# Weights used as they land in plain float32, with even and odd blocks in two halves of TensorE's columns

## What was changed

The split and its tiles are gone, and so are the high and low parts of the activations. A matmul reads the weight slot itself in float32. For the stages other than v and pool the activations have 64 columns; even blocks write partitions 0 to 63 of the bank and odd blocks 64 to 127, and the same fold adds the two halves. The weight slots go from 8 to 15, and a slot is free when TensorE has finished its unit. The gathers have 3 slots of their own, so 18 in all. Evacuations and the work that follows a group stand one to two units earlier in each engine's program. GpSimd has no work between its first squares and the gathers; VectorE makes the attention output in one instruction for each four tiles.

```diff
-RAW = 8
-SPLIT = 3
-ZSLOTS = 4
+RAW = 15
+ZSLOTS = 3
 SLOTS = ZSLOTS + RAW
-TAIL = 6
+TAIL = 4
...
             def load_unit(u):
                 if u >= RAW:
-
-                    sp.wait_ge(lod_ok, u - RAW + 1)
-                    sp.wait_ge(lop_ok, u - RAW + 1)
+                    sp.wait_ge(unit_done, u - RAW + 1)
...
-                if ZSLOTS <= n < SLOTS:
-
-                    u = last_unit(n - ZSLOTS)
-                    pool.wait_ge(lod_ok, u + 1)
-                    pool.wait_ge(lop_ok, u + 1)
+                elif n < SLOTS:
+
+                    pool.wait_ge(unit_done, N_UNITS - RAW + n - ZSLOTS + 1)
...
-            def split(u):
-                act.wait_ge(w_landed[u % RAW], 16 * (u // RAW + 1))
-                if u >= SPLIT:
-                    act.wait_ge(unit_done, u - SPLIT + 1)
-                act.activation(w_hi[:, u % SPLIT], w_raw[:, u % RAW], ACT.Copy).then_inc(hi_ok, 1)
...
-            def low(u):
-                d = dve_tiles(u)
-                dve.wait_ge(hi_ok, u + 1)
-                dve.tensor_tensor(w_lo[:, u % SPLIT, 0:d], w_raw[:, u % RAW, 0:d], w_hi[:, u % SPLIT, 0:d].bitcast(F32),
-                                  ALU.subtract).then_inc(lod_ok, 1)
...
+                pe.wait_ge(w_landed[s], 16 * (u // RAW + 1))
                 for n in range(BLOCK):
-                    if n == 0:
-                        pe.wait_ge(lod_ok, u + 1)
-                    if n == dve_tiles(u):
-                        pe.wait_ge(lop_ok, u + 1)
                     k = BLOCK * j + n
-                    first, end = j == 0 and n == 0, last and n == BLOCK - 1
-                    wh, wl = w_hi[:, s, n], w_lo[:, s, n]
+                    w = w_raw[:, s, n]
                     if name in ("v", "pool"):
-                        pe.matmul(bank[:, :], xa[:, k, 1], wh, start=first, stop=False)
-                        pe.matmul(bank[:, :], xa[:, k, 0], wh, start=False, stop=False)
-                        ins = pe.matmul(bank[:, :], xa[:, k, 0], wl, start=False, stop=end)
+                        ins = pe.matmul(bank[:, :], xg[:, k], w, start=j == 0 and n == 0, stop=last and n == BLOCK - 1)
                         continue
-                    if name == "val":
-                        a = z[:, k, g].rearrange("p s t -> p (s t)")
+                    if name == "u":
+                        a = xg[:, k, TOK:WIN]
+                    elif name == "key":
+                        a = op[0][:, BLOCK * (g // 4) + n]
+                    elif name == "val":
+                        a = z[:, k, g]
+                    elif name == "query":
+                        a = hgd[:, k, 0]
                     else:
-                        a = op[0 if name in ("out", "key", "query") else 1][:, BLOCK * (g // 4) + n if name == "key" else k]
-                        a = a.rearrange("p s t -> p (s t)")
-                    pe.matmul(bank[:, :], a, wh, start=first, stop=False)
-                    ins = pe.matmul(bank[:, :], a, wl, start=False, stop=end)
+                        a = op[0 if name == "out" else 1][:, k]
+
+                    half = slice(n % 2 * TOK, n % 2 * TOK + TOK)
+                    ins = pe.matmul(bank[half, :], a, w, start=j == 0 and n < 2, stop=last and n >= 2)
                 ins.then_inc(unit_done, 1)
...
-                if u == L_O + 7:
...
+                if u == L_O + 2:
                     dve.wait_ge(sq_ps, 8)
                     mean(rst[:, R_N3:R_N3 + 1], ps_s[:, 3:4], D)
...
                 for i in range(2):
-                    if u == L_QY[i] + 5:
+                    if u == L_QY[i] + 2:
                         best_keys(i)
-                    if u == L_QY[i] + 6:
                         best_pairs(i)
-                    if u == L_QY[i] + 7:
                         expert_numbers(i)
```

More of the change, by code:

```diff
@@ new lines, in hybrid_block @@
+    xg = at("xg", [P, KT, WIN], F32, r_a)
+    x_fm = at("x_fm", [P, KT, WIN], F32, r_a + 8 * KB)
+    x_sq = at("x_sq", [P, KT, WIN], F32, r_a + 16 * KB)
+    v_tm = at("v_tm", [P, DA], F32, r_a + 24 * KB)
+    xp = at("xp", [P, DA], F32, r_a + 28 * KB)
+    poolw = at("poolw", [P, NA, 256], F32, r_a + 32 * KB)
+    sguw = at("sguw", [P, NA, TOK], F32, r_a + 40 * KB)
+    sgub = at("sgub", [P, NA, TOK], F32, r_a + 42 * KB)
+    bands = at("bands", [P, 4, TOK], F32, r_a + 44 * KB)
+    u_fm = at("u_fm", [P, NA, TOK], F32, r_a + 46 * KB)
@@ new lines, in hybrid_block @@
+    mixed = at("mixed", [P, NA, TOK], F32, r_a + 48 * KB)
+    y_pool = at("y_pool", [P, NA, TOK], F32, r_a + 50 * KB)
+    yb = at("yb", [P, NA, TOK], F32, r_a + 52 * KB)
+    memt = at("memt", [P, MT, D], F32, r_a)
+    z = at("z", [P, KT, XH, TOK], F32, r_a + 16 * KB)
+    t_fm = at("t_fm", [P, KT, 2, TOK], F32, r_a + 32 * KB)
+    mem_sq = at("mem_sq", [P, D], F32, r_a + 40 * KB)
+    r_spread = at("r_spread", [P, MT, P], F32, r_a + 48 * KB)
+    memf = at("memf", [P, KT, M], F32, r_a + 56 * KB)
@@ L121, in hybrid_block @@
+    n3 = at("n3", [P, D], F32, r_a)
+    out_sq = at("out_sq", [P, D], F32, r_a)
+    gfin = at("gfin", [P, D], F32, r_a + 8 * KB)
+    z_slots = [at(f"z_slot{n}", [P, D], F32, r_a + off * KB) for n, off in enumerate((16, 24, 48))]
+    hgd = at("hgd", [P, KT, 2, TOK], F32, r_a + 32 * KB)
+    keyf = at("keyf", [P, 2 * PH, NK], F32, r_a + 56 * KB)
+    acc = at("acc", [P, D], F32, r_a + 64 * KB)
     raw_slots = at("raw_slots", [P, RAW, D], F32, r_raw)
-    slot = [z_slots[:, n] for n in range(ZSLOTS)] + [raw_slots[:, n] for n in range(RAW)]
@@ L133, in hybrid_block @@
[L133 to L140, removed]
+    slot = [t[:, :] for t in z_slots] + [raw_slots[:, n] for n in range(RAW)]
+    r_top = r_a + 40 * KB
     s_w = at("s_w", [P, 2, NK], F32, r_top)
@@ L309, in gather @@
                                         ).then_inc(rows_in[n % SLOTS], 16)
[L311 to L330, removed]
+            for c in range(4):
+                c4 = slice(4 * c, 4 * c + 4)
+                pool.wait_ge(x_in[c], 16)
+                pool.tensor_tensor(x_sq[:, c4], x_fm[:, c4], x_fm[:, c4], ALU.mult).then_inc(xsq_ok, 1)
+            pool.tensor_copy(h[:, :, :], x_fm[:, :, TOK:WIN]).then_inc(h_init, 1)
+            for n in range(2 * TILES):
                 gather(n)
@@ L370, in operand @@
                 four = slice(BLOCK * g, BLOCK * g + BLOCK)
+                act.wait_ge(t_ok, e - FOLD0 + 1)
                 src = ps_t[e % 2][:, 0:BLOCK * TOK].rearrange("p (k t) -> p k t", t=TOK)
[L372 to L375, removed]
-                else:
-                    act.wait_ge(t_ok, e - FOLD0 + 1)
-                dst = op[1] if name in ("out", "val") else op[0]
-                act.activation(dst[:, four, 0], src, ACT.Copy).then_inc(op_hi, 1)
+                if name == "q":
+                    act.activation(op[0][:, four], src, ACT.Copy).then_inc(q_ok, 1)
+                else:
+                    act.activation(op[1][:, four], src, ACT.Copy).then_inc(val_ok, 1)
             def queries(i, e):
@@ L435, in _ @@
             for u in range(N_UNITS + TAIL):
[L436 to L442, removed]
-                if u == 5:
+                if u == 3:
                     root(1, rst[:, R_WIN:R_WIN + 1])
-                if u == 11:
+                if u in ENDS:
+                    evacuate(ENDS[u])
+                if u == 8:
                     root(2, ln_st[:, 13:14])
-                if u == FIRST["out"] + 23:
-                    root(3, rst[:, R_N2:R_N2 + 1])
-                if u == L_MEM + 10:
-                    root(4, mst[:, :])
-                for m in range(MT):
-                    if u == L_MEM + 5 + 4 * m:
-                        act.wait_ge(memt_ok, 4 * m + 4)
-                        if m == 0:
-                            act.wait_ge(mix_lo, 2)
-                        else:
-                            act.wait_ge(msq_ok, 1)
-                        act.activation(mem_sq[:, :], memt[:, m], ACT.Square, accum_out=mst[:, m:m + 1]).then_inc(msq_ok, 1)
-                if u == L_O + 8:
-                    root(5, rst[:, R_N3:R_N3 + 1])
-                if u - 2 in ENDS:
-                    evacuate(ENDS[u - 2])
-                if u - 3 in ENDS:
-                    e = ENDS[u - 3]
+                if u - 1 in ENDS:
+                    e = ENDS[u - 1]
+                    if GROUPS[e][0] == "u":
+                        gelu_u(GROUPS[e][1])
                     if GROUPS[e][0] in ("q", "val"):
@@ L469, in _ @@
                         queries(GROUPS[e][1], e)
-                if u - 4 in ENDS and GROUPS[ENDS[u - 4]][0] in ("out", "o"):
-                    operand(ENDS[u - 4])
-                if u - 5 in ENDS and GROUPS[ENDS[u - 5]][0] == "query":
-                    query_scores(GROUPS[ENDS[u - 5]][1])
-                if u == 20:
+                if u == FIRST["out"] + 18:
+                    root(3, rst[:, R_N2:R_N2 + 1])
+                if u == 16:
                     act.wait_ge(band_ps, 1)
@@ L477, in _ @@
```

(138 more changed lines are left out.)

149 lines of the change are left out of this document (39 added, 110 removed).

## The program it belongs to

```python
def layer(x, mem):                                  # x (512, 2048), mem (256, 2048), all float32
    n = rmsnorm(x, g_mix)
    u, v, xp = gelu(n @ w_in[:, :1024]), gelu(n @ w_in[:, 1024:2048]), n @ w_in[:, 2048:]
    ya = spatial_gating_unit(u, v, ln_g, ln_b, w_s, b_s)
    yb = multiscale_pool(xp, pool_w, pool_scale)
    h = x + concat(ya, yb) @ w_out                  # 2048 x 2048
    q = rmsnorm(h, g_xattn) @ w_q                   # four heads of 512
    k, v = split(rmsnorm(mem, g_mem) @ w_kv)        # 2048 x 4096
    h = h + softmax(q k^T / sqrt(512)) v @ w_o
    n = rmsnorm(h, g_peer)
    s = (n @ w_query) against sub_keys              # 8 heads x 2 halves x 128 keys
    idx, gates = top16 of the sums of two top16s    # 128 experts for each token
    h = h + sum(gates * gelu(peer_u[idx] . n) * peer_v[idx])
    return rmsnorm(h, g_final)
```

## Where the time went without the edit

| | before |
|---|---|
| time, median of 3 runs | 842.95 us (839.19 to 845.0) |
| span of the profiled execution, slowest core | 839.2 us (cores: 833.9 to 839.2) |
| TensorE busy, weight loads of TensorE | 395.5 us, 306.0 us |
| VectorE busy | 675.2 us |
| ScalarE busy | 315.5 us |
| GpSimd busy | 506.5 us |
| mean DMA rate | 319 GB/s |
| chain that ended last, by engine | DVE 34%, DMA 32%, PE 15%, POOL 10% |
| its largest lines before the gathers | DVE w_lo L534 16%, DMA w_raw 8% |

### One profiled run, no edit

The page is one execution under the profiler, slowest core; times in us unless marked ns, Lnnn a source line. Parts: engine busy times, 40 slices in busy tenths (PEclk is TensorE's granted clock), DMA queues, the critical chain, the costliest instruction groups (busy, mean ns, idle before and its releaser), DMA issues.

```text
span 838.7 us, 5570 instructions; the slowest of 8 cores (833.9 to 839.2 us)
## 1 busy us (share of the span) xinstructions
PE 395.5 (47%) x1828; PEld 306.0 (36%) x1828; DVE 675.2 (81%) x640; ACT 315.5 (38%) x311; POOL 506.5 (60%) x258
## 2 busy tenths in 40 slices
PE   2889878787999998777546500000000000000025
PEld 2767766675888786665434200000000000000001
DVE  3679789977977789898958999999777777777774
ACT  4676666587858677565633211011000000000002
POOL 3495787758756569868487575788423348538300
PEclk9899988999999999799968555555555555555558
DMA  8999999999999599999479999999999999999994
GB/s 249 325 333 342 338 341 333 343 339 345 338 340 331 214 307 317 339 344 328 163 244 315 297 334 341 341 343 333 338 337 343 345 334 341 336 335 339 342 340 151
DMA packets 37487, 267.13 MB, mean 319 GB/s; under 512 B 4177, under 2 KB 4305, under 8 KB 5329
## 3 DMA queue, kind: packets, MB, share of 16 engines
q1 hardware_dynamic: 19026, 132.55, 47.3%
q0 software_dynamic: 18432, 134.23, 47.3%
HBM read 266.24 MB, written 0.52 MB: 318 GB/s over the span
## 4 chain that ended last, share of the span: by engine, by line
DVE 34%; DMA 32%; PE 15%; POOL 10%; issue 5%; ACT 4%; SPq 0%; ACTq 0%; POOLq 0%; DVEq 0%
DMA raw_slots<-peer_v,idx 21%; DVE w_lo L534 16%; DMA w_raw<-weights 8%; DVE raw_slots L798 5%; POOL raw_slots L307 4%; DMA raw_slots<-peer_u,idx 4%; PE ps_g L888 4%; PE ps_g L889 3%; ACT w_hi L340 3%; POOL z_slots L307 3%; DVE z_slots L798 2%; POOL w_lo L285 2%; DVE sq L559 2%; PE ps_x L949 2%; PE ps_t L899 2%
## 5 line engine op out<-in xcount | busy, mean ns | idle before, releaser
L285 POOL TENSOR_TENSOR w_lo<-w_raw,w_hi 128x512 fp32r<-128x512 f32 (+1 forms) x120 | 291.4, 2445 | 117.5 <-ACT w_hi L340 117.2
L534 DVE TENSOR_TENSOR w_lo<-w_raw,w_hi 128x1536 fp32r<-128x1536 f32 (+1 forms) x120 | 263.7, 2214 | 53.5 <-ACT w_hi L340 52.7
L340 ACT ACTIVATE w_hi<-w_raw 128x2048 fp32r<-128x2048 f32 x120 | 227.1, 1909 | 28.3 <-DMA w_raw<-weights 16.1
L888 PE MATMUL ps_g<-w_hi,op 128*128 128x512 f32 x352 | 157.7, 448 | 65.0 <-DVE w_lo L534 35.1
L1049 PE MATMUL ps_g<-acc,cst 128*64 128x512 f32 x4 | 3.6, 1067 | 339.0 <-DVE acc L815 339.0
L889 PE MATMUL ps_g<-w_lo,op 128*128 128x512 f32 x352 | 147.6, 419 | 0.0
L1049 PEld LDWEIGHTS ps_g<-acc,cst 128*64 128x64 f32 x4 | 0.7, 216 | 341.9 <-issue 341.9
L815 DVE SCALAR_TENSOR_TENSOR acc<-raw_slots,coef,acc 128x2048 f32<-128x2048 f32 x40 | 94.1, 2353 | 28.4 <-DMA raw_slots<-peer_v,idx 28.3
L307 POOL DMA_INDIRECT raw_slots<-peer_v,idx x44 | 65.1, 1479 | 72.0 <-DVE acc L815 51.5
L888 PEld LDWEIGHTS ps_g<-w_hi,op 128*128 128x128 f32 x352 | 72.2, 205 | 95.2 <-DVE w_lo L534 31.6
L307 POOL DMA_INDIRECT raw_slots<-peer_u,idx x40 | 69.5, 1736 | 44.4 <-DVE raw_slots L798 15.6
(11 more groups left out here) (176 smaller groups left out, 586.9 us busy)
## 6 DMA issues: line engine op xcount, KB each, us to landing
w_raw<-weights SPq DMA_DIRECT2D x120, 1024.0 KB, 15.5
memf<-mem_f SPq DMA_DIRECT2D x1, 2048.0 KB, 23.9
x_fm<-x_win SPq DMA_DIRECT2D x4, 256.0 KB, 12.7
poolw<-pool_w SPq DMA_DIRECT2D x1, 1024.0 KB, 28.4
keyf<-keys SPq DMA_DIRECT2D x1, 1024.0 KB, 11.6
raw_slots<-peer_v,idx POOLq DMA_INDIRECT x44, 34.1
raw_slots<-peer_u,idx POOLq DMA_INDIRECT x40, 16.2
out<-acc SPq DMA_DIRECT2D x2, 256.0 KB, 3.3
```

The lines of the kernel that those rows point to most:

```text
L285: pool.tensor_tensor(w_lo[:, u % SPLIT, d:], w_raw[:, u % RAW, d:], w_hi[:, u % SPLIT, d:].bitcast(F32), ALU.subtract).then_inc(lop_ok, 1)
L340: act.activation(w_hi[:, u % SPLIT], w_raw[:, u % RAW], ACT.Copy).then_inc(hi_ok, 1)
L534: dve.tensor_tensor(w_lo[:, u % SPLIT, 0:d], w_raw[:, u % RAW, 0:d], w_hi[:, u % SPLIT, 0:d].bitcast(F32), ALU.subtract).then_inc(lod_ok, 1)
L888: pe.matmul(bank[:, :], a, wh, start=first, stop=False)
```

## Forecast, written ahead of the run

Memory was taken as the bound: 120 weight units at 341 GB/s, 781 us for 266.2 MB, the rest idle memory. 843 less 31 us of regained idle is 812, less 2 for smaller dips, 810 us; range 799 to 823 us.

## Measured

Run time went down by 3.9%.

The changed kernel takes 809.62 us (median of 4 runs, 809.22 to 810.79), beside 843.63 us for the kernel before on the same chip. The ratio is 0.9612 (95% interval 0.9575 to 0.9649), so it is 3.9% faster.

The account below looks back on a forecast made before the run.

Parts of the forecast that it names:

- Idle memory as the measure, 31 us to regain: Weight stream, slices 14 to 16 and 19 to 22: DMA below 341 GB/s, worth 31 us, nearly all expected back.
- Expert numbers some 35 us earlier: End of the weight stream: units and expert numbers come about 35 us earlier, gathers follow the weights without a hole.
- TensorE's price of a unit before: Products of a weight unit: two float32r products (451 and 422 ns) equal one float32 product's two passes; 3.4 us in turns.
- TensorE's busy time falls by 27 to 200 us: TensorE's 395.5 us fall by about 27 us at least, some 200 us with overlap; v and pool units get cheaper.
- Turn-taking is absorbed by fifteen slots: Column halves taking turns: 3.4 us a unit against 3.08 us a landing makes TensorE lag, but fifteen slots (46 us) absorb it.
- the branch in which they don't: Column halves taking turns instead of overlapping: a unit costs TensorE 3.4 us instead of about 1.7 us.
- The rival, turn-taking and a fall of the clock: Halves take turns, waits for landings drop the clock to 1.2 GHz: 20 units at 6.8 us, about 885 us; slower: 0.04.
- Stage changes hidden by the slots: At stage changes, where TensorE still waits for the residual, the waits should hide behind the weight slots; no size given.

## Afterwards

### Why the prediction was right, and where a step of it was wrong

**The main cause.** Before the change every weight unit went through ScalarE, VectorE and GpSimd before TensorE could use it, and the memory ran dry behind them. With only the form of the products changed, split kept, the kernel took 848.5 us (ratio to before 1.003). With the split taken out too, but still 8 slots and the old order of the work, it took 814.1 us (0.962), and the full change gives 0.961. So removing the split is the cause, worth 34 us; float32 products in two halves are what makes it possible without more TensorE time. The fifteen slots and the new order close a last hole of 5 to 8 us of memory time between 260 and 320 us, which does not show in the ratios.

**Idle memory as the measure, 31 us to regain: right.** The prediction counted the slices in which the DMA rate fell under 341 GB/s. In slices 2 to 22 the lack went from 33 us to 2 us, and the median fell by 34 us. Predicted were 810 us, measured 809.6; that the two agree to half a microsecond is chance.

**Expert numbers some 35 us earlier: right.** They came at 383.8 instead of 420.4 us, and the gathers followed the weights without a hole.

**TensorE's price of a unit before: wrong.** The prediction took the two float32r products of a block for the two passes of a float32 product and put a unit of the kernel before at 3.4 us. It added up the durations of 451 and 422 ns, but these overlap: the records start 0.23 us apart, and a unit cost 1.8 us. A duration in this view is longer than the price, 0.39 against 0.23 us for a float32r record and 0.59 against 0.43 us for a float32 one; the distance from start to start is the price. For the changed kernel its two prices, 3.4 us in turns and 1.7 us with overlap, came out (eight records at 0.43 us, or four pairs of them), but by luck: summed durations made the float32r product nearly twice too dear, and a float32 record costs nearly twice a float32r one.

**TensorE's busy time falls by 27 to 200 us: wrong.** It went from 395.5 to 391.2 us. A float32 record costs 0.43 us at full width, nearly twice a float32r one; two overlapping halves bring it back to 0.22 us. The v and pool units, expected to become cheaper, have 8 records at 0.43 us, 3.4 us a unit (2.7 us before), more than the 3.08 us of a landing.

**"Turn-taking is absorbed by fifteen slots": wrong.** With neighbouring blocks in the same half the kernel took 874.1 us, 3.4% more than before. TensorE had no idle moment from 80 to 480 us, the last product of its last unit started at 484.8 instead of 416.9 us, and the memory fell to 29 GB/s from 440 to 460 us. The price of 3.4 us was right; left out of the sum was what else TensorE does between the units. Four units with their fold and square sums took 14.4 us against 12.3 us of landings, and scores and attention come on top. The forecast came out only because the halves do overlap; the branch in which they don't was thought harmless and would have reversed the verdict.

**The rival, turn-taking and a fall of the clock: its two halves did not meet.** The prediction said that turn-taking together with a clock of 1.2 GHz, which it expected from waits for landings, would give 885 us. It read the clock of the kernel before as 0.9 or more up to 400 us; the row shows 0.8 in slices 2, 6 and 7, and 0.7 in slice 17. In the changed kernel the halves overlapped, but the clock did fall at one such wait: TensorE waited 6.4 us for a landing (110.5 to 116.9 us), the granted clock was 0.50 until 126 us, and a unit took 3.7 us instead of 1.9. It cost nothing, as the DMA share stayed at 1.00; from 200 to 360 us the clock was 1.00.

```profile
116.94 3.68 PE L768 MATMUL ps_g<-w_raw,op 128*64 128x512 f32 x8 [6.43 <-DMA w_raw<-weights]
```

When the halves took turns, TensorE waited for no landing and the clock was 1.00 from 200 to 480 us. The clock mattered where a wait was put in: with the split back in the new order (886.6 us), 3.9 us of idle TensorE was followed by granted clock 0.50 and records at half rate. A page's rule stands beside this row: the Trainium skill, "TensorE: Matmul & The Clock Gate", section "Why this matters for your kernels", asks for no idle gaps between bursts of products, lest the throughput drop; the trace agrees, with clock 0.50 after the 3.9 us.

**Stage changes hidden by the slots: right for the changed order.** The changed kernel with 8 slots took 822.8 us instead of 809.6 and had a hole at 267 to 328 us, and an early one at 62 to 123 us. In the old order, without the split, 8 slots reached 814.1 us. (In the new order the work behind a group stands earlier by up to five or six units and not by one to two: evacuations by two, the expert numbers by five.) The early hole comes with a slow clock: it is there on the six cores with clock 0.81 to 0.84 from 42 to 60 us, and on none of the cores with 1.00, in either order. The later one is deeper in the new order, 273 to 296 GB/s from 260 to 320 us against 296 to 315, at about the same clock, so part of the 9 us is the order. How large that part is in the time, and why the order deepens this hole, stays open. Fifteen slots in the old order were not tried.

### What to carry to other kernels

When a stream is meant to run at the memory's rate, add up the slices where it does not: if the cause of the holes goes, that sum is the forecast of the gain (31 us here, 34 measured). Price a pipelined product by the distance of starts, never by its duration. Before trusting a slot count to absorb a slower engine, add the other work that engine has in that stage: 104 units at 3.4 us against 3.08 us a landing lag by 33 us, which 46 us of slots would hold, but with folds, square sums, scores and attention between them the lag outgrew the slots.

### What the runs showed of the hardware

- Float32 products of 64 columns (moving 512): in alternating halves one record of each half starts every 0.43 us, so 0.22 us a record; in the same half 0.43 us a record, as at the full 128 columns. Half the columns alone save nothing. At a change of half, records of the next group started beside the last ones of the group before.
- Elementwise work of VectorE depended on whether GpSimd was subtracting beside it. The squares of h (128x256, the same instruction) took 415 to 2586 ns in the kernel before, and 417 to 421 ns in the one after. Groups by shape, before and after:

```profile
L559 DVE TENSOR_TENSOR sq<-h 128x256 f32<-128x256 f32 x16 | 18.3, 1185 | 0.7
```

```profile
L481 DVE TENSOR_TENSOR sq<-h 128x256 f32<-128x256 f32 x16 | 6.0, 419 | 0.0
```

  With the split removed in the old order they took 415 to 427 ns, so it is the split that did it, and part of its price was paid by instructions that have nothing to do with it. The slowest square, in the kernel before:

```profile
386.81 2.55 POOL L285 TENSOR_TENSOR w_lo<-w_raw,w_hi 128x1024 fp32r<-128x1024 f32 x1
387.06 2.59 DVE L559 TENSOR_TENSOR sq<-h 128x256 f32<-128x256 f32 x1
```

  The Trainium skill, "SBUF — State Buffer", section "SBUF: two separate sides", says that GpSimd and VectorE's instructions with two SBUF inputs share a port pair which one of them holds for its whole instruction; the trace agrees: this square ends 0.28 us after the subtraction, and so does each of the other eleven that took over 0.9 us (0.28 to 0.29 us).
